# Seven block products for eight in the third layer's projection and attention stage

**Trace summary.** The page is one execution under the profiler, slowest core; times in us unless marked ns, Lnnn a source line. Parts: engine busy times, 40 slices in busy tenths (PEclk is TensorE's granted clock), DMA queues, the critical chain, the costliest instruction groups (busy, mean ns, idle before and its releaser), DMA issues.

```text
span 1970.8 us, 27094 instructions
## 1 busy us (share of the span) xinstructions
PE 1666.1 (85%) x11952; PEld 1076.6 (55%) x11952; DVE 592.0 (30%) x1003; ACT 307.8 (16%) x605; POOL 17.9 (1%) x18
## 2 busy tenths in 40 slices
PE   7999999999999999999999966676766666666667
PEld 4988966898799558899885422222222222222222
DVE  2866622465555553365533000000000000000001
ACT  2140413342211122321411000000000000000001
POOL 2000001000000000000000000000000000000000
PEclk8999999999999999999999988877777787878889
DMA  9732280444295135303559999999999999999998
GB/s 316 255 132 87 86 299 25 150 171 169 86 336 169 64 115 196 128 2 83 185 211 395 429 432 432 430 434 430 435 430 432 432 430 434 430 434 430 432 433 339
DMA packets 109573, 558.60 MB, mean 283 GB/s; under 512 B 14312, under 2 KB 49197, under 8 KB 95789
## 3 DMA queue, kind: packets, MB, share of 16 engines
q1 hardware_dynamic: 108857, 556.09, 70.2%
q10 hardware_dynamic: 628, 1.20, 0.2%
HBM read 556.22 MB, written 1.05 MB: 283 GB/s over the span
## 4 chain that ended last, share of the span: by engine, by line
PE 62%; DMA 35%; ACT 1%; DVE 1%; issue 1%; SPq 0%; ACTq 0%; DVEq 0%
DMA ring<-in_w_exp_up 17%; DMA ring<-in_w_exp_down 16%; PE ps L393 9%; PE ps L2592 7%; PE ps L989 7%; PE ps L4353 6%; PE ps L878 4%; PE ps L565 4%; PE ps L4305 4%; PE ps L606 4%; PE ps L2838 3%; PE ps L3415 1%; PE ps L707 1%; DMA ring<-in_w_ada 1%; PE ps L986 1%
## 5 line engine op out<-in xcount | busy, mean ns | idle before, releaser
L4353 PE MATMUL ps<-ring,xn 128*32 128x512 f32 x1984 | 306.8, 773 | 167.5 <-DMA ring<-in_w_exp_up 113.6
L4353 PEld LDWEIGHTS ps<-ring,xn 128*32 128x32 f32 x1984 | 71.3, 137 | 361.1 <-issue 182.4
L4305 PE MATMUL ps<-ring,hT 128*32 128x512 f32 x960 | 146.5, 763 | 103.7 <-DMA ring<-in_w_exp_down 103.2
L4474 DVE TENSOR_TENSOR hT<-hT,ps 128x512 f32<-128x512 f32 x16 | 11.0, 688 | 564.0 <-PE ps L4353 564.0
L393 PE MATMUL ps<-hT,ring 128*128 128x256 f32 x752 | 163.9, 379 | 0.8 <-issue 0.8
L393 PEld LDWEIGHTS ps<-hT,ring 128*128 128x128 f32 x752 | 142.5, 190 | 21.6 <-issue 2.3
L4305 PEld LDWEIGHTS ps<-ring,hT 128*32 128x32 f32 x960 | 34.2, 134 | 205.0 <-DMA ring<-in_w_exp_down 118.6
L4166 PEld LDWEIGHTS ps<-xn,xs 128*128 128x128 f32 x512 | 62.0, 191 | 55.3 <-issue 54.7
L878 PE MATMUL ps<-hT,ring 128*128 128x256 f32 x384 | 91.6, 385 | 0.4 <-issue 0.3
L4478 DVE COPY xn<-ps 128x512 f32<-128x512 f32 x16 | 11.1, 691 | 239.6 <-PE ps L4305 239.6
L4412 ACT ACTIVATE hT<-ps 128x512 f32<-128x512 f32 x16 | 9.6, 597 | 447.1 <-PE ps L4353 447.1
(11 more groups left out here) (630 smaller groups left out, 2010.5 us busy)
## 6 DMA issues: line engine op xcount, KB each, us to landing
ring<-in_w_exp_gate SPq DMA_DIRECT2D x28, 4096.0 KB, 23.5
ring<-in_w_exp_up SPq DMA_DIRECT2D x28, 4096.0 KB, 25.3
ring<-in_w_exp_down SPq DMA_DIRECT2D x27, 4096.0 KB, 23.5
ring<-in_w_in SPq DMA_DIRECT2D x27, 2048.0 KB, 8.1
ring<-in_w_ffn_in SPq DMA_DIRECT2D x11, 2048.0 KB, 8.9
ring<-in_w_exp_gate SPq DMA_DIRECT2D x7, 2048.0 KB, 10.7
ring<-in_w_ffn_out SPq DMA_DIRECT2D x5, 2048.0 KB, 14.5
ring<-in_w_exp_up SPq DMA_DIRECT2D x5, 2048.0 KB, 13.9
```

Of the source, the lines that this page charges most:

```text
L4305: last = nc.tensor.matmul(k.ps[32 * i:32 * i + 32, Y + h, :], act_t[:, i, j, :], down_row(e, 2 * GATES + j, i, opening)[:, h * BANK:(h + 1 ...
L4353: last = nc.tensor.matmul(hidden_block(j, bank), xe[:, 2 * n + cc, :], hidden_columns(slot(e, q, EFF, opening)[:, cc, :], j), start=n == 0 ...
```

**Starting point.**

| | before |
|---|---|
| median of three | 1972.57 us |
| profiled execution | 1972.56 us, span 1970.8 us |
| TensorE busy | 1666.1 us (85%) |
| VectorE, ScalarE, GpSimd busy | 592.0, 307.8, 17.9 us |
| moved by DMA | 558.60 MB, mean 283 GB/s |
| chain that ended last | TensorE 62%, DMA 35% |

**Computes.**

```
projected = h @ w_in                                  # (256 x 1024) @ (1024 x 5888)
gate_na, gate_rw, gate_mem = split(sigmoid(merge_logit), 3)
mixed = (gate_na * y_na + gate_rw * y_rw + gate_mem * y_mem) @ w_out
```

**Change tried.** Five tiles of the projection become seven-product tiles: three of 512 columns for the RWKV rows and latents (columns 1152 to 2688, the last 128 stay an ordinary part) and the two gate tiles. The token sums are made by VectorE at the stage's start, the weight sums of the two gate tiles by GpSimd. The stage gets a function of its own in place of the general `project`. In the attention stage the first of the four gate tiles stays ordinary, the other three become seven-product tiles; their token sums are made by GpSimd, their weight sums by VectorE, and the fill is spread anew. The load of expert tile 10 moves to the recurrence's stage, and some loads at the start of the merge wait for the last gate tile's ends. (`first_end`, `third_sum` and `fourth_sum` are the three parts of the former `later_sums`.) In the first layer one semaphore is replaced by a shared count.

```
+class SevenGates(SevenFill):
...
+    def make_sums(self, k, pool):
+        def subtract(out, a, b):
+            k.nc.gpsimd.tensor_tensor(out, a, b, ALU.subtract).then_inc(k.pools, 1)
+        for i, (slot, before, _) in enumerate(self.tiles):
+            pool.wait_ge(k.w_landed[slot], 16 * (before + 1))
+            if i:
+                self.product_done(pool, i - 1, "p5")
+            subtract(self.t1, self.weights(k, i, 0, 1), self.weights(k, i, 0, 0))
+            self.weights_done(pool, i, "t1")
+            subtract(self.weights(k, i, 0, 1), self.weights(k, i, 1, 1), self.t1)
+            self.product_done(pool, i, "p2")
+            self.weights_done(pool, i, "t2")
+            subtract(self.weights(k, i, 0, 0), self.weights(k, i, 0, 1), self.weights(k, i, 0, 0))
+            subtract(self.weights(k, i, 1, 0), self.weights(k, i, 1, 0), self.weights(k, i, 0, 1))
...
 # third_projection, TensorE
+        k.wait_finished(pe, "vector", "gpsimd")
+        seven(rows, 0)
+        k.wait_finished(pe, "scalar")
+        seven(rows, 1)
+        turn_memory(pe)
+        seven(rows, 2)
+        rows.vector_done(pe, 1, "ends")
+        eight(part_m)
+        rows.vector_done(pe, 2, "ends")
+        eight(part_q)
+        low_rank(slice(0, 64), 0)(pe)
+        eight(part_k)
+        low_rank(slice(64, 128), 1)(pe)
+        eight(part_keys)
+        eight(part_values)
+        bonus_and_norms(pe)
+        for i, part in enumerate((part_keys, part_values)):
+            pe.wait_ge(k.psum_free[part["first_slot"]], part["copied"][part["first_slot"]] + 2)
+            seven(gates, i)
...
 # third_projection, VectorE
+        rows.first_sums(k, dve, 0)
+        k.wait_finished(dve, "tensor", "scalar", "gpsimd")
+        sums.make_on_vector(k, dve)
+        rows.later_sums(k, dve, 0)
+        rows.first_sums(k, dve, 1)
         dve.wait_ge(mem_summed, 1)
...
+        rows.ends(k, dve, 0)
+        rows.later_sums(k, dve, 1)
+        rows.first_sums(k, dve, 2)
+        rows.ends(k, dve, 1)
+        rows.vector_done(dve, 1, "ends")
+        mix(6, 8, 0, 0)
+        k.vchain(shifted(0, 8, 0, 0))
+        rows.later_sums(k, dve, 2)
+        mix(6, 8, 1, 0)
+        k.vchain(shifted(0, 8, 1, 0))
+        rows.ends(k, dve, 2)
...
+        gates.first_end(k, dve, 1)
         nc.vector.tensor_copy(s.decay_c.rearrange("p d j -> p (d j)"), L.rearrange("p d (j s) -> p (d j) s", s=64)[:, :, 63])
...
+        gates.ends(k, dve, 0)
+        gates.ends(k, dve, 1)
...
 # group_norm_and_attentions, TensorE
-        more = fill.products(k, pe)
+        more = chain(fill.products(k, pe), sevens.products(k, pe))
...
 # group_norm_and_attentions, VectorE
         centre()
+        sevens.first_sums(k, dve, 0)
         finish(0)
+        sevens.first_end(k, dve, 0)
         shift(2)
+        sevens.third_sum(k, dve, 0)
         shift(3)
         weigh(2)
+        sevens.fourth_sum(k, dve, 0)
         weigh(3)
-        normalise()
+        sevens.first_sums(k, dve, 1)
         finish(2)
+        sevens.ends(k, dve, 0)
+        sevens.later_sums(k, dve, 1)
         shift(4)
         shift(5)
         weigh(4)
         weigh(5)
-        copy_rw(6)
+        sevens.first_sums(k, dve, 2)
         finish(4)
+        normalise()
+        sevens.ends(k, dve, 1)
         shift(6)
         shift(7)
         weigh(6)
         weigh(7)
+        sevens.later_sums(k, dve, 2)
+        gain_and_gate()
         finish(6)
+        copy_rw(6)
+        sevens.ends(k, dve, 2)
...
 # third_merge_and_experts, loads
-        issue(k, sp, m.loads[3:])
+        issue(k, sp, m.loads[3:4])
         issue(k, sp, ahead[0:1])
+        fill.vector_done(sp, 2, "ends")
+        issue(k, sp, m.loads[4:])
```

More of the change, by code:

```diff
@@ L903, in __init__, with make_on_vector, wait_made @@
         self.ready = k.count["pools"] + earlier + 4
+    def make_on_vector(self, k, dve):
+        k.vchain(k.nc.vector.tensor_tensor(self.s1, self.tokens(k, 1, 0), self.tokens(k, 1, 1), ALU.add))
+        k.vchain(k.nc.vector.tensor_tensor(self.s2, self.s1, self.tokens(k, 0, 0), ALU.subtract))
+        k.nc.vector.tensor_tensor(self.s4, self.tokens(k, 0, 1), self.s2, ALU.subtract)
+        k.vchain(k.nc.vector.tensor_tensor(self.s3, self.tokens(k, 0, 0), self.tokens(k, 1, 0), ALU.subtract))
+        dve.sem_inc(k.vectors, 1)
+    def wait_made(self, k, engine):
+        if self.made:
+            engine.wait_ge(k.vectors, self.made)
+        else:
+            engine.wait_ge(k.pools, self.ready)
+    made = None
     def tokens(self, k, t, kh):
@@ L942, in __init__, with rooms @@
         room = k.store[:, 2048:2048 + 7 * S]
-        self.t1 = room[:, 0:4 * S].rearrange("p (c n) -> p c n", n=S)
-        self.chain = [room[:, (4 + n) * S:(5 + n) * S].rearrange("p (c n) -> p c n", n=P) for n in range(2)]
-        self.partial = room[:, 6 * S:7 * S].rearrange("p (c n) -> p c n", n=P)
+        self.rooms(room[:, 0:4 * S], [room[:, n * S:(n + 1) * S] for n in (4, 5)], room[:, 6 * S:7 * S])
+    def rooms(self, t1, chain, partial):
+        self.t1 = t1.rearrange("p (c n) -> p c n", n=S)
+        self.chain = [ap.rearrange("p (c n) -> p c n", n=P) for ap in chain]
+        self.partial = partial.rearrange("p (c n) -> p c n", n=P)
     def product_done(self, engine, i, name):
@@ L1005, in products @@
             if i == 0:
-                pe.wait_ge(k.pools, sums.ready)
+                sums.wait_made(k, pe)
             for last in multiply(i, 2, self.weights(k, i, 1, 1), sums.s4, True):
@@ L1013, in products @@
             last.then_inc(self.done, 1)
+            self.vector_done(pe, i, "t2")
             self.vector_done(pe, i, "c11")
@@ L1048, in later_sums, with third_sum, fourth_sum @@
         self.combine(k, self.place_of(i, 0, 0), self.place_of(i, 0, 0), self.blocks(k, i, 1), ALU.add, "c11")
+    def third_sum(self, k, dve, i):
         self.vector_done(dve, i, "t2")
         self.combine(k, self.weights(k, i, 0, 0), self.weights(k, i, 0, 1), self.weights(k, i, 0, 0), ALU.subtract, "t3")
+    def fourth_sum(self, k, dve, i):
         self.combine(k, self.weights(k, i, 1, 0), self.weights(k, i, 1, 0), self.weights(k, i, 0, 1), ALU.subtract, "t4")
+    def later_sums(self, k, dve, i):
+        self.first_end(k, dve, i)
+        self.third_sum(k, dve, i)
+        self.fourth_sum(k, dve, i)
     def ends(self, k, dve, i):
@@ L1078, with __init__ @@
 class SevenParts(SevenFill):
-    def __init__(self, k, name, parts, sums):
-        super().__init__(k, name, [(w, place) for w, place, _ in parts], sums)
+    def __init__(self, k, name, parts, sums, earlier=None):
+        super().__init__(k, name, [(w, place) for w, place, _ in parts], sums, earlier=earlier)
         self.by_rows = [by_rows for _, _, by_rows in parts]
@@ L1091, in place_of, with __init__, weights_done, vector_done @@
         return self.tiles[i][2](t, j)
+class SevenGates(SevenFill):
+    POOL_SUMS = 4
+    def __init__(self, k, name, tiles, sums, earlier):
+        super().__init__(k, name, tiles, sums, earlier=earlier)
+        self.k, self.pools_before = k, k.count["pools"]
+        steps = [(i, step) for i in range(len(tiles)) for step in ("c11", "ends")]
+        self.place = {(0, "c11"): 1, (1, "c11"): 2, (0, "ends"): 3, (1, "ends"): 4}
+        assert len(self.place) == len(steps)
+    def weights_done(self, engine, i, step):
+        engine.wait_ge(self.k.pools, self.pools_before + self.POOL_SUMS * i + ("t1", "t2", "t3", "t4").index(step) + 1)
+    def vector_done(self, engine, i, name):
+        if name in ("c11", "ends"):
+            super().vector_done(engine, i, name)
+        else:
+            self.weights_done(engine, i, name)
+    def make_sums(self, k, pool):
[12 more added lines that the diff above has]
+            subtract(self.weights(k, i, 1, 0), self.weights(k, i, 1, 0), self.weights(k, i, 0, 1))
 def seven_channels(chan, chunk):
@@ L1455, in first_projection @@
     p0, a0 = p0 + 1, a0 + 1
-    z_ready = k.sem("first_z_ready")
     l0 = k.count["loads"]
     MAGNITUDE, DECAYS, REST, DIAG, ROWS, SHIFTED, NORMALISED, COPIED = [v0 + n for n in range(1, 9)]
-    SOFTPLUS, SQUARES, NORMS, SCALES = [a0 + n for n in range(1, 5)]
+    SOFTPLUS, SQUARES, NORMS, SCALES, GATED = [a0 + n for n in range(1, 6)]
     RUNNING, ROW_SUMS, NORM_SUMS, TURNED, PAIRS = [p0 + n for n in range(1, 6)]
@@ L1650, in _ @@
         copy_others(5)
-        silu(Z, k.tokens(1536)[:, :, 0:512]).then_inc(z_ready, 1)
+        silu(Z, k.tokens(1536)[:, :, 0:512]).then_inc(k.activations, 1)
         copy_first(6)
@@ L1731, in _ @@
         k.finish(dve, "vector")
-    k.advance(products=1 + 5, vectors=8, activations=1 + 4, loads=1, pools=4)
+    k.advance(products=1 + 5, vectors=8, activations=1 + 5, loads=1, pools=4)
 def delta_and_attention(k, s, fill, qT, kT, v, scale, mask, gate, out, yT, ahead, sevens, seven_gates):
@@ L3046, in second_layer @@
     first = third_layer_first_tile(k)
-    stream = third_layer_stream(k)
-    ffn_out(k, f, act, first, stream.ahead())
```

(297 more changed lines are left out.)

12 lines of the change are left out of this document (5 added, 7 removed).

**Forecast.** TensorE was taken to set the pace up to the third layer's merge, full DMA engines from about 1037 us. Net saving 9.3 - 3 - 1.5 - 1 = about 4 us gave 1968.5 us, range 1964 to 1973.5.

**Outcome.** The kernel now needs 0.69% more time.

The kernel became slower: 1986.51 us (median of six, 1985.59 to 1990.17) against 1972.21 us before, a ratio of 1.0069 (95% interval 1.0058 to 1.008). The profiled execution took 1990.17 us, span 1988.4 us.

A forecast was written before the change was run, and what follows sets the result against it.

The forecast's parts named there:

- the last gate tile's seventh product: End of the projection: it waits for the previous gate's ends, behind VectorE's norms and decays; 1 to 2 us lost.
- The saving per tile: Projection and attention stage: 13.86 us falls to 12.70 us; eight tiles save 9.3 us gross.
- The wait for the queries' weights: Projection: the 128-column part gives TensorE about 3.5 us of work while these weights need 6.9 us; about 3 us lost.
- 3.5 us less 1 us of stalls: Attention stage: 3.5 us gross saving, less 1 us allowed for stalls from some 22 us more VectorE work.
- The end follows the merge nearly one for one: From about 1037 us DMA engines are full; TensorE's earlier savings should come off the end one for one.
- The way to the other side: Late GpSimd gate sums, held-back softmax chains: TensorE waits some 3 us per head pair; about 1976 us; slower by over 0.2%: 0.14.

**Why the prediction was wrong.**

The forecast was 1968.5 us, a gain of 4; the kernel lost 14.3 us (1986.51 against 1972.21).

**The main cause: GpSimd's weight sums slowed VectorE's chain, on which TensorE then waited.** At the end of the projection VectorE has a chain of six operations on 128x1536 f32 elements (norms, decays). The change put GpSimd's eight block subtractions at that place, five of them beside the chain. While both engines read SBUF, a VectorE operation took 3.0 to 3.9 us instead of 1.76, and a GpSimd sum 3.75 to 3.89 instead of 2.35. The first addition of the second gate tile's results, queued behind that chain, came so late that TensorE, which needs it before the tile's fifth product, stood still for 8.06 us and ran on at 1.2 GHz for some 5 us. The two gate tiles took 36.23 us; with GpSimd's sums cut to 32 of 1024 columns, and nothing else changed, they took 25.14 us and the kernel 1974.99 us, 11.5 less. A VectorE sum of one operand in PSUM and one in SBUF kept its 0.42 us beside GpSimd. The Trainium skill states the rule (SBUF — State Buffer, section Who interferes with whom): a VectorE instruction with two SBUF inputs contends with a GpSimd instruction that reads SBUF; this trace agrees (1.74 and 3.90 us for the same shape without and with GpSimd).

The step that failed: the prediction had the last gate tile's seventh product wait for the additions of the tile before, which VectorE reaches only behind its chain of norms and decays, and priced the wait at 1 to 2 us. The chain was named rightly; the term was mis-sized, for nothing in it stands for GpSimd's work beside the chain. The measured term is 11 us (36.23 - 25.14). The product was also not the one named: the fifth waited, for an addition of its own tile, and the seventh did not wait. Without GpSimd's full sums there was no wait at all (25.14 us for two tiles of about 12.6).

**The second cause was not in the sum at all: the moved load.** The load of expert tile 10 (2 MB) went from the projection to the start of the recurrence's stage, where TensorE issues a row of 64x64 products (384 records). In the middle of them TensorE paused 2.00 us with nothing to wait for that the profile shows, and then had a granted clock of 0.50 (1.2 GHz) for over 6 us: 5.2 us more for that opening. With the load put in the attention stage instead the kernel took 1980.7 us (5.8 less) and the pause was gone; the kernel before, with only this load moved, took 1977.2 us (4.7 more than 1972.53). So the load is the cause, and the two causes add up: without both the kernel took 1969.88 us. By what path the load stops TensorE was not isolated. The profile shows that instructions arrive over a DMA queue of their own in pieces of 16 KB (five packets, 0.08 MB, between 862 and 890 us). In the changed kernel the pause began as the load ended (872.4 us); in the kernel before with the load moved it ended at 863.2 us, with 0.33 MB of the load still to come. The Trainium skill (Runtime: NRT & Kernel Launch, section Instruction fetch mechanics) says that an engine fetches its program in such blocks through a DMA queue and that the cost is mostly hidden; if the load delays a block, here it was not.

**What was right.** The saving per tile (12.63 against 13.86 us) was as estimated. The wait for the queries' weights was put at 3 us and was 3.5 us of TensorE's idle time (3.2 us in the three kernels that keep the change); it used up the saving of the three row tiles (93.65 against 93.81 us up to the gates). In the attention stage 3.5 us less 1 us of stalls was forecast, and 2.84 us came off (74.17 against 77.01). The end follows the merge nearly one for one: 15.87 us at the merge, 17.6 us in the spans. With both causes removed the kernel took 1969.88 us, 2.65 us less than before, where 4 were forecast; that kernel leaves out most of GpSimd's sums, so it shows the size of the error and is no price for a whole kernel.

**The way to the other side** that was named, late GpSimd sums and held-back softmax chains, did not happen: TensorE waited for VectorE (the weight sum that the waiting product needs was ready at 844.60 us, 11.7 us before it started), and the attention stage became shorter.

**What stays open.** The rest of the recurrence took 5.44 us more in the profiled execution (64.39 against 58.95), with another pause of 1.91 us at 927.5 and a granted clock of 0.50 after it. The kernel before has a spell at 0.50 in that stage too, elsewhere (899 to 905 us). In one profiled execution of each, the stretch stayed long with the gate sums cut and the load in its early place (62.91 us), and was as before with the load later (58.56 us, with both edits 59.16 us); but the kernel before with the load moved had 57.03 us. The pause of 1.91 us falls into another 2 MB load, of a gate tile's weights, issued at 922.06 us; the kernel before makes that load among the same products (issued at 911.02 us) at a granted clock of 1.00 and without such a pause. So a load beside such products does not always bring one, and no run isolated what sets these pauses.

**What to carry to other kernels.**

Before giving GpSimd work that reads SBUF, look at which VectorE operations run at that time: if they read two operands from SBUF and lie on a chain that another engine waits for, price the chain at about twice its length (here six operations took 20.0 us for 10.5), and put the sums where VectorE reads PSUM or idles. A load moved into a stretch of many small matmuls can cost time even when the DMA engines are empty (here 4.7 to 5.8 us): look in the trace for pauses of TensorE with nothing to wait for, and add what the lower clock after them costs. When a sum is made, list every line of the diff, the moved load too, and give each a price or a reason for none.

**What the runs showed of the hardware.**

- VectorE and GpSimd, reading SBUF at once, slowed each other: VectorE's 128x1536 f32 operations took 3.0 to 3.9 us for 1.76, GpSimd's 128x1024 f32 subtraction 3.75 to 3.89 us for 2.35, and the ends of the operations alternate as if the engines took turns. A VectorE addition with one operand in PSUM kept its 0.42 us.
- A pause of 1.65 or 2.00 us in TensorE's stream of 64x64 matmuls was followed by a spell at 1.2 GHz that cost more than the pause: with the 2 MB load beside it the opening took 21.1 to 25.0 us, and without it 15.6 to 16.1 us. Another 2 MB load among such matmuls went without a pause in the kernel before.
